# The second mixture's route taken from the raw sum, with the norm applied afterwards

### What does this kernel compute?

```python
h = _layer_norm(ALPHA * h + y, ln_g[i, 0], ln_b[i, 0])
y = _memory_attention(h, mem, mem_wq[i], mem_wk[i], mem_wv[i], mem_wo[i])
h = _layer_norm(ALPHA * h + y, ln_g[i, 1], ln_b[i, 1])
y = _grouped_moe(h, router_w, router_b, w1[i], w3[i], w2[i])
h = _layer_norm(ALPHA * h + y, ln_g[i, 2], ln_b[i, 2])
...
def _grouped_moe(x, router_w, router_b, w1, w3, w2):
    scores = jax.nn.sigmoid((xt @ router_w).astype(jnp.float32))
    biased = scores + router_b.astype(jnp.float32)
    grouped = biased.reshape(n, N_GROUPS, EXPERTS_PER_GROUP)
    group_score = jnp.sum(lax.top_k(grouped, TOP_K)[0], axis=-1)
    group_sel = jnp.argmax(group_score, axis=-1)
...
    _, expert_idx = lax.top_k(masked, TOP_K)
    sel = jnp.take_along_axis(scores, expert_idx, axis=-1)
    gates = sel / jnp.sum(sel, axis=-1, keepdims=True)
...
    for e in range(N_EXPERTS_2):
        hid = jax.nn.silu(xt @ w1[e]) * (xt @ w3[e])
        out = out + gate_dense[:, e, None].astype(xt.dtype) * (hid @ w2[e])
```

### What does the change do?

The last residual sum is made token half by token half, and each half, not yet normalised, is turned and put through the router at once; the gain of the norm is folded into the router's weights. The logits are put right with the mean, the reciprocal deviation and two sums over the router's columns, which are made early in the kernel (two small matmuls beside the feed-forward block). The gather reads the centred rows and scales them by the reciprocal deviation in its selection matrix; the bias of the norm is added as the gathered rows are split. The normalised rows `H`, the scaled copy `XS`, which ScalarE now makes, and the choice of two experts come later: half of `H` before the picks, the rest with the choice in the first turn of the expert loop, between half panels 3 and 4. The splits of the first half panels 1 and 2 also move.

```diff
-FILL_CHOICE = {1: 24, 2: 26}
+FILL_CHOICE = {1: 24, 2: 34}
...
+            pe.wait_ge(S("small_operands_ready"), 1)
+            for i in range(2):
+                last = mm(ps[:, 7, T + 16 * i:T + 16 * (i + 1)], ONES, ROUTER_SUMS[:, i, :], start=True, stop=True)
+            last.then_inc(S("factor_turned"), 1)
...
             def route(k, ready, value, src):
                 if k == 2:
                     turn_by_tokens(src, ready, value)
-                pe.wait_ge(S("router_split"), 1)
+                if k == 2:
+                    keep_busy(10, 0)
                 E, G = MOES[k]["experts"], MOES[k]["groups"]
                 for kc in range(KC):
...
-                keep_busy(FILL_CHOICE[k], 6)
-                pe.wait_ge(S("chosen"), k)
+                keep_busy(FILL_CHOICE[k], 6 if k == 1 else 0)
+                pe.wait_ge(S("chosen"), 2 * k - 1)
...
-                                      (PR_SCALED if k == 1 else PR)[:, tc, :], start=(tc == 0), stop=(tc == 1))
+                            last = mm(ps[:, kc // 2, kc % 2 * P:kc % 2 * P + P], (H if k == 1 else CENTRED)[:, tc, kc * P:(kc + 1) * P],
+                                      PR_SCALED[:, tc, :], start=(tc == 0), stop=(tc == 1))
...
-                        if first and j == 1:
+                        if first and j == (1 if k == 1 else 3):
                             find_rows(0)
...
+                        if isinstance(it, int) and k == 2 and j == 6:
+                            act.wait_ge(S("h_ready"), 6)
+                            A(XS[:, :, :], H[:, :, :], ACT.Copy, scale=ALPHA).then_inc(S("xs_ready"), 1)
...
+            def centred_squares(tc):
+
+                n_["ln"] += 1
+                act.wait_ge(S("mean_ready"), n_["ln"])
+                A(w_(2048, HALVES, D)[:, tc, :], H[:, tc, :], ACT.Square, bias=mean[:, tc:tc + 1], accum_out=ssq[:, tc:tc + 1])\
+                    .then_inc(S("centred_squares"), 1)
+
             first_high(2, 1)
-            layer_norm()
+            centred_squares(0)
             columns_high(None)
+            centred_squares(1)
+            logit_rows(2)
+            root()
             A(table_root, ONES[:, 0:1], ACT.Sigmoid)
-            logit_rows(2)
-            act.wait_ge(S("logits_ready"), 4)
-            A(LG, ps[:, 5, 32:64].rearrange("p (a e) -> p a e", e=16), ACT.Sigmoid).then_inc(S("router_by_act"), 1)
+            act.wait_ge(S("chosen"), 2)
+            A(LG, LG, ACT.Sigmoid).then_inc(S("router_by_act"), 1)
             first_high(2, 2)
             experts(2)
             A(table_root, ONES[:, 0:1], ACT.Sqrt)
...
+            def last_add_by_tokens():
+
+                u = UNIT["Co1"]
+                for tc in range(HALVES):
+                    if tc == 0:
+                        dve.wait_ge(S("sums_ready"), 4)
+                    else:
+                        unit_ready(dve, u)
+                    h = H[:, tc, 512:1024]
+                    add = V.scalar_tensor_tensor(h, h, ALPHA, PAIRS[u % 2][:, tc, :], MUL, ADD, accum_out=halves_sum[:, 2 * tc + 1:2 * tc + 2])
+                    add.then_inc(S("h_updated"), 1)
+                    dve.wait_ge(S("h_updated"), 5 + tc)
+                    n_["ln"] += 1
+                    step(V.tensor_tensor(mean[:, tc:tc + 1], halves_sum[:, 2 * tc:2 * tc + 1], halves_sum[:, 2 * tc + 1:2 * tc + 2], ADD))
+                    V.tensor_scalar(mean[:, tc:tc + 1], mean[:, tc:tc + 1], -1.0 / D, None, MUL).then_inc(S("mean_ready"), 1)
+                    dve.wait_ge(S("mean_ready"), n_["ln"])
+                    if tc == 0:
+                        g = row(gain_row[0])
+                    last = V.scalar_tensor_tensor(CENTRED[:, tc, :], H[:, tc, :], mean[:, tc:tc + 1], brow[:, gain_row[0], :], ADD, MUL)
+                dve.sem_inc(S(f"unit_read{u % 2}"), 1)
+                use_row(gain_row[0], last)
...
-                        if first and j == 4:
+                        if first and k == 2 and j == 4:
+                            second_choice()
+                            pick(0)
+                        if first and j == (4 if k == 1 else 5):
                             first_places()
...
-            layer_norm("h_ready", summed=True)
-
             columns_low(None)
-            V.tensor_scalar(XS[:, :, :], H[:, :, :], ALPHA, None, MUL).then_inc(S("xs_ready"), 1)
+            dve.wait_ge(S("centred_squares"), n_["ln"])
+            V.tensor_scalar(var, ssq, 1.0 / D, LN_EPS, MUL, ADD).then_inc(S("variance_ready"), 1)
+            rsqrt()
+            step(V.tensor_tensor(mean, mean, rstd, MUL))
+            for tc in range(HALVES):
+                last = V.scalar_tensor_tensor(TA[:, tc, :], GAIN_BIAS_ROWS[:, 0:16], mean[:, tc:tc + 1], GAIN_BIAS_ROWS[:, 16:32], MUL, ADD)
+            step(last)
+            dve.wait_ge(S("logits_ready"), 4)
+            for tc in range(HALVES):
+                last = V.scalar_tensor_tensor(LG[:, tc, :], ps[:, 5, 32 + 16 * tc:48 + 16 * tc], rstd[:, tc:tc + 1], TA[:, tc, :], MUL, ADD)
+            last.then_inc(S("chosen"), 1)
             dve.wait_ge(S("router_by_act"), 2)
             step(V.tensor_tensor(BI, LG, rbias.rearrange("p (a n) -> p a n", a=1).broadcast_to([P, 2, 16]), ADD))
             g4 = lambda t: t.rearrange("p a (g m) -> p (a g) m", m=4)
@@ -2813,24 +2883,39 @@
             gs = V0.rearrange("p (a g) -> p a g", g=4)
             first_best(gs, 2, 4, V1[:, 0:2], SEL[:, :, 0:4], TA[:, :, 0:4])
             dve.sem_inc(S("chosen"), 1)
+            bias_row = row(1 - gain_row[0])
+
+            def scale_rows(tc):
+
+                return V.scalar_tensor_tensor(H[:, tc, :], CENTRED[:, tc, :], rstd[:, tc:tc + 1], bias_row, MUL, ADD)
+
+            scale_rows(0)
 
             step(V.tensor_scalar(O1[:, :, 0:4], SEL[:, :, 0:4], -1.0, REMOVED, ADD, MUL))
             step(V.tensor_copy(V0.rearrange("p (a g) -> p a g", g=4), O1[:, :, 0:4]))
             step(V.tensor_tensor(g4(BI), g4(BI), V0.rearrange("p (a n) -> p a n", n=1).broadcast_to([P, 8, 4]), ADD))
             first_picks(2)
+            first_low(2, 1)
+            first_gathered_low(2)
             first_low(2, 2)
-            first_gathered_low(2)
-            first_best(BI, 2, 16, V1[:, 0:2], O0, TA)
-            remove(BI, O0)
-            first_best(BI, 2, 16, V1[:, 0:2], O1, TA)
-            step(V.tensor_tensor(O0, O0, O1, ADD))
-            step(V.tensor_tensor(O0, O0, LG, MUL))
-            step(V.tensor_reduce(V1[:, 0:2], O0, X, ADD))
-            step(V.reciprocal(V1[:, 0:2], V1[:, 0:2]))
-            step(V.tensor_tensor(CB[:, :, 0:16], O0, r3(V1[:, 0:2], 16), MUL))
-            V.tensor_copy(add_at[:, :], SPARE)
-            ranks(2)
-            experts(2, XS)
+
+            def second_choice():
+
+                first_best(BI, 2, 16, V1[:, 0:2], O0, TA)
+                remove(BI, O0)
+                first_best(BI, 2, 16, V1[:, 0:2], O1, TA)
+                step(V.tensor_tensor(O0, O0, O1, ADD))
+                step(V.tensor_tensor(O0, O0, LG, MUL))
+                step(V.tensor_reduce(V1[:, 0:2], O0, X, ADD))
+                step(V.reciprocal(V1[:, 0:2], V1[:, 0:2]))
+                step(V.tensor_tensor(CB[:, :, 0:16], O0, r3(V1[:, 0:2], 16), MUL))
+                V.tensor_copy(add_at[:, :], SPARE)
+                ranks(2)
+                use_row(1 - gain_row[0], scale_rows(1))
+                gain_row[0] = 1
+                dve.sem_inc(S("h_ready"), 2)
+
+            experts(2, XS, second_choice)
```

More of the change, by code:

```diff
@@ L338, in program @@
         PAIRS = [ps[:, 0:2, :], ps[:, 2:4, :]]
+        LN_COLS, GAIN_BIAS_ROWS, ROUTER_SUMS = big_small[:, 584:600], big_small[:, 600:632], w_(8192, 2, 16)
+        CENTRED = w_(8192, HALVES, D)
         HC, CO, SQ = w_(0, KC, PADDED), w_(2304, KC, T), w_(0, KC, T)
@@ L664, in _ @@
                 pool.dma_start(dst, src.partition_broadcast(P)).then_inc(S("small_loaded"), 16)
+            pool.dma_start(LN_COLS, ins["ln_columns"]).then_inc(S("small_loaded"), 16)
             row(0, ins["od_pw2_b"][0].partition_broadcast(P))
@@ L757, in turn_factor @@
             def turn_factor(name):
-                n = 1 + (name == "gate")
-                pe.wait_ge(S("factor_rows"), n)
+                pe.wait_ge(S("factor_rows"), 1 + (name == "gate"))
                 for tc in range(2):
@@ L907, in output @@
                         last.then_inc(S("parts_read"), 1)
+                    return last
                 if tag == "C":
@@ L927, in attention @@
                 output(0, 1, (0, 1))
-                output(1, 1, (0,))
+                last = output(1, 1, (0,))
                 if tag != "C":
@@ L931, in attention @@
                     turn_half(0)
+                else:
+                    last.then_inc(S("sums_ready"), 1)
                 output(1, 1, (1,))
@@ L1224, in fox_sums @@
             def fox_sums():
-                pe.wait_ge(S("fox_log"), 1)
+                pe.wait_ge(S("small_operands_ready"), 2)
```

(57 more changed lines are left out.)

21 lines of the change are left out of this document (9 added, 12 removed).

### What did one profiled run look like?

One profiled execution on the slowest core, in us unless ns is written; L12 is line 12 of the kernel. 1 busy time (PEld: TensorE's weight loads), 2 busy tenths in 40 slices (PEclk: granted clock), 3 DMA queues, 4 the chain that ended last, 5 costly groups with the idle time before them and its releaser, 6 DMA issues. The chain is left out here.

```text
span 2172.7 us, 30889 instructions
## 1 busy us (share of the span) xinstructions
PE 2132.4 (98%) x11990; PEld 1836.0 (85%) x11990; DVE 1705.5 (78%) x1517; ACT 1358.0 (63%) x1163; POOL 96.5 (4%) x109
## 2 busy tenths in 40 slices
PE   8999999999999999999999999999999999999997
PEld 8998999888888888888888888888799888788886
DVE  5755655797588988888888988888866764888887
ACT  5444333536467777777777777777765444577775
POOL 1010000020000000000000000000000000000000
PEclk9999999999999999999999999999999999999999
DMA  9463555574389999999999999999944163699995
GB/s 322 167 179 97 177 198 180 210 213 161 114 300 394 376 394 357 395 373 381 372 382 381 367 387 366 395 357 397 346 167 169 51 225 116 222 378 389 376 377 219
DMA packets 279913, 620.78 MB, mean 286 GB/s; under 512 B 11048, under 2 KB 39920, under 8 KB 279824
## 3 DMA queue, kind: packets, MB, share of 16 engines
q1 hardware_dynamic: 269760, 586.76, 74.0%
q0 software_dynamic: 10064, 32.76, 5.1%
HBM read 603.41 MB, written 12.58 MB: 284 GB/s over the span
## 5 line engine op out<-in xcount | busy, mean ns | idle before, releaser
L2564 DVE TENSOR_TENSOR w_low<-ring,w_high 128x2048 fp32r<-128x2048 f32 x426 | 971.3, 2290 | 130.1 <-ACT w_high L1764 129.0
L1764 ACT ACTIVATE w_high<-ring 128x2048 fp32r<-128x2048 f32 x426 | 815.2, 1917 | 166.9 <-PE ps L851 166.9
L850 PE MATMUL ps<-w_high,parts 128*128 128x512 f32 x1928 | 747.5, 388 | 0.0
L849 PE MATMUL ps<-w_high,parts 128*128 128x512 f32 x1560 | 616.9, 395 | 1.6 <-DVE parts L2244 1.4
L851 PE MATMUL ps<-w_low,parts 128*128 128x512 f32 x1560 | 608.5, 390 | 0.0
L850 PEld LDWEIGHTS ps<-w_high,parts 128*128 128x128 f32 x1928 | 362.5, 188 | 70.3
L1950 DVE TENSOR_TENSOR w_low<-ring,w_high 128x2048 fp32r<-128x2048 f32 (+2 forms) x125 | 280.3, 2255 | 101.7 <-ACT w_high L1485 100.6
L849 PEld LDWEIGHTS ps<-w_high,parts 128*128 128x128 f32 x1560 | 293.1, 188 | 63.9 <-issue 5.9
L851 PEld LDWEIGHTS ps<-w_low,parts 128*128 128x128 f32 x1560 | 292.8, 188 | 62.8
L1485 ACT ACTIVATE w_high<-ring 128x2048 fp32r<-128x2048 f32 (+2 forms) x125 | 235.1, 1885 | 140.1 <-PE ps L851 130.9
L849 PE MATMUL ps<-XT_high,w_high 128*128 128x256 f32 x1088 | 310.9, 286 | 4.7 <-DVE parts L1941 2.9
(11 more groups left out here) (451 smaller groups left out, 1493.1 us busy)
## 6 DMA issues: line engine op xcount, KB each, us to landing
ring<-in_od_moe_gu SPq DMA_DIRECT2D x224, 1024.0 KB, 8.2
ring<-in_od_moe_down SPq DMA_DIRECT2D x112, 1024.0 KB, 8.3
ring<-in_w SPq DMA_DIRECT2D x96, 1024.0 KB, 8.4
ring<-in_ev_ffn_gu SPq DMA_DIRECT2D x22, 1024.0 KB, 6.9
ring<-in_xa_wkv SPq DMA_DIRECT2D x8, 2048.0 KB, 9.2
ring<-in_od_pw_w SPq DMA_DIRECT2D x6, 2048.0 KB, 9.8
ring<-in_w_in SPq DMA_DIRECT2D x6, 2048.0 KB, 8.0
ring<-in_ev_ffn_down SPq DMA_DIRECT2D x11, 1024.0 KB, 5.0
```

The lines of the kernel that those rows point to most:

```text
L849: mm(out_, xh, wh, start=start, stop=False)
L850: mm(out_, xl, wh, start=False, stop=False)
L1764: A(w_high[:, j % SPLITS, :], ring[:, j % NS, :], ACT.Copy).then_inc(moe_sem(k, "high"), 1)
L2564: V.tensor_tensor(w_low[:, j % SPLITS, :], ring[:, j % NS, :], w_high[:, j % SPLITS, :].bitcast(F32), SUB)\
```

### What were the times without the change?

| what | before |
|---|---|
| median of three runs | 2174.74 us |
| the profiled execution: its time, its span | 2174.55 us, 2172.7 us |
| TensorE, VectorE, ScalarE busy over the span | 98%, 78%, 63% |
| last matmul of the attention's output projection starts | 1858.85 us |
| first matmul on an expert's weights starts | 1881.93 us |
| 1905 to 2172 us: TensorE busy, granted clock, DMA | 256.09 us, 0.99, 348 GB/s |

### What happened to the run time?

About level: a run takes 0.2% more time than it did.

| kernel | median, runs | ratio to the kernel before, 95% interval |
|---|---|---|
| before | 2175.58 us, 15 | |
| changed | 2179.54 us, 15 (2177.28 to 2183.8) | 1.002, 1.0012 to 1.0027 |

The changed kernel is 4.0 us slower. Its profiled execution took 2181.03 us with a span of 2179.2 us, against 2174.55 and 2172.7.

The account below looks back on a forecast made before the run. Serial engine steps bound the stretch to the first expert matmul, then TensorE, with VectorE's splits only just in time. Terms -4.3 + 4.5 + 0.5 + 0.6 gave about 1 us slower: 2176 us, range 2170.5 to 2181.

Parts of the forecast that it names:

- The gain ahead of the expert matmuls: Between residual add and first expert matmul: columns split 6 us earlier, scores 4.9 us, first expert matmul 4.3 us earlier.
- The stall at half panel 4: First turn: VectorE's 6.4 us of moved work delays half panel 4's split to 16.1 us, stalling TensorE 4.5 us.
- VectorE without lead: Behind the stall at half panel 4, VectorE runs without lead in its splits, put at 0.5 us lost.
- The work beside the feed-forward block: Extra small operations beside the feed-forward block cost up to 1 us, entered in the sum as 0.6 us.
- The late stores: In the weight stream: 2.5 MB of H and XS stores, 7 us of traffic, make half panels late, stalling TensorE: 2181 us.

### Why was the prediction right in range and direction, and 2.7 us short?

It forecast about 1 us slower, no measurable change, 2176 us with a range up to 2181. The kernel took 2179.54 us, 4.0 us slower (ratio 1.002, 1.0012 to 1.0027), inside the range and at the border of 0.2%. Of the 3.5 us between 2176 and 2179.54 us, 0.8 us belong to the kernel before, whose median over 15 runs was 2175.58 instead of 2174.74 us; the terms of the sum were +1.3 us and the change measured 4.0 us, so they were 2.7 us short.

**The main cause.** VectorE's work was moved from a place where it had time to a place where it had almost none. The change gains 2.9 us before the first expert matmul (19.9 instead of 22.8 us from the end of the output projection) and loses 6.7 us in the first turn (the pass over the first group's 24 half panels) behind it (277.4 instead of 270.7 us to the last split). VectorE's choice of experts, the other half of the normalised rows and the picks, 6.2 us in all, now stand between the splits of half panels 3 and 4 (pieces of 1 MB of weights, counted from 0; 12 matmuls each). Without them VectorE would have waited 1.5 us there for ScalarE's part of half panel 4 (ready at 1890.4 us), its split would have ended 11.0 us after the first expert matmul, and TensorE wanted it at 11.6: 0.6 us to spare. That leaves 6.2 - 1.5 - 0.6 = 4.1 us, and TensorE does start half panel 4 at 15.8 instead of 11.6 us, 4.2 us later. It idled for 4.0 us of it, and the granted clock was then 0.51 for 3.4 us: 1.5 us more. The last 0.95 us of the 6.7 were lost at a wait for a store.

That store leads to a second loss of the same kind: the stores of the rows (2.5 MB) went from the idle time of the queues into the weight stream, and the first scattered store (which adds the outputs of a turn to the sums in memory, and which VectorE waits for in the first turn) stands behind them (issued at 1909.8 instead of 1889.1 us). It is a wait for nothing but order, as in the first turn that store has only spare rows to write to; a kernel that leaves this first one out was not tried. In the changed kernel with its stores early only 1.1 us came back (2178.34 us), which is within noise. With the choice back in its old place and late stores the kernel was 4.3 us slower than the changed one (2184.02 us): the stall was gone, but TensorE stood 6.4 us behind the store, and the start was 2.4 us later. With both undone, and the gather kept at full clock by more transposes of the identity, it took 2173.71 us, 1.8 us under the kernel before, which the interval does not quite separate from it (ratio 0.9992, 0.9983 to 1.0001). The two with early stores store the centred rows instead of the normalised ones, so they compute something else and show only what the times are made of. Either loss covers the other: taken away alone, neither gives back its size. With early stores the stream takes 276.6 us with the choice between half panels 3 and 4, and 271.7 us with it back.

**The gain ahead of the expert matmuls, forecast 4.3 us: right as a mechanism, 2.9 us measured.** Counted from the end of the projection, the columns came 6.3 us earlier (forecast 6), the scores 5.5 us (4.9), the gather 4.6 us (4.3 for the first expert matmul). What was missing is the clock: the gather ran at a granted clock of 0.51 and took 5.47 instead of 3.84 us. With eight more idle transposes ahead of it the gather took 3.84 us and the stretch 18.3 instead of 22.8 us, a gain of 4.5 us. The Trainium skill, "TensorE: Matmul & The Clock Gate", section "Terms", puts the price of such a stretch at its length times the share of clock taken away, which makes an estimate of 1.7 us for 3.4 us at half; the traces show 1.6 us at the gather and 1.5 us behind the stall.

**The stall at half panel 4, forecast 4.5 us: right.** 4.2 us, by the chain that was forecast: VectorE's work between the two splits took 6.2 us, forecast 6.4.

**No term for the clock: the step that failed.** The sum took every duration at full clock, in a change that opens idle gaps on TensorE (0.95 us ahead of the gather, 4.0 us in the stall). The two half-clock stretches cost 3.1 us, more than the 2.7 us that the forecast was short of; the other terms make up the difference (0.2 us more gained and 0.3 us less stalled, 0.4 us less for the early work, 0.45 us more behind the stall). That is how the time is made up, and not what could be had back: with TensorE kept busy in the gaps both stretches went, and the kernel still took 2181.46 us, as TensorE then stood 3.4 us behind the scattered store, with another 3.4 us of half clock behind that.

**VectorE without lead, forecast 0.5 us.** Behind the stall and its clock the first turn lost another 0.95 us, but at VectorE's wait of 2.4 us for the scattered store rather than for lack of lead: the term was near in size for another reason.

**The work beside the feed-forward block, forecast up to 1 us and 0.6 us in the sum.** Timed alone it costs 0.2 us (0.9993 to 1.0011), nothing that can be measured.

**The late stores, named as the strongest way to slower at 5 us.** In the changed kernel they cost 1.1 us, within noise. That it is small, and the outcome inside the range, is luck: the stall covers it. VectorE waits 2.4 us for the scattered store with the stall and 6.5 us without, which fits with TensorE's standstill giving the stores time to land. With the choice back and the gather at full clock they cost 8.1 us (2182.05 us with late stores, 2173.71 us with early ones; +6.4 and -1.8 us against the kernel before). Moving VectorE's wait for the scattered store three half panels later brought back 5.6 us of it. In that run ScalarE waited 13 times for weights that landed late, 13.6 us in all, and with early stores never; that these waits make up the remaining 2.5 us is likely but not measured by itself. The Trainium skill, "DMA: Bandwidth & Descriptors", section "Issuing engines are not separate DMA queues", says that DMAs run on the same 16 engines whichever engine issued them; the traces agree, as weights issued by SyncE landed late in 13 cases with the stores issued by GpSimd in the stream, and in none with them ahead of it.

### What carries over to other kernels?

Work that leaves a serial stretch has to go somewhere: before counting the gain, add up what the receiving engine must now do between two of its deadlines, and count the bytes that move from an idle queue into a full one, and what waits for them in order. When an undo makes things worse, look for the wait that the first one had hidden, and take both away before judging either. And where a change opens idle time on TensorE, put the half-clock stretch that may follow into the sum.

### What was not expected of the hardware?

In the changed kernel a gap of 0.95 us ahead of the gather was followed by a granted clock of 0.51 over it, while the kernel before, with two gaps of 0.97 us around its turn of the rows, kept 1.00. What sets the two apart is not shown. Of the profiled kernels with the changed route, the three without eight more transposes of the identity in that gap all ran the gather at half clock (5.47, 5.47 and 6.73 us), and the five with them all at full speed (3.84 us). A stretch at half clock also occurred among the mixers in some profiles and not in others (at 1576 us in the changed kernel, absent in the same kernel with its stores early), a part that nothing in the change touches; the mean granted clock of single runs of the kernel before ranged from 0.996 to 0.999. Whether such stretches explain all of the wider spread of the changed kernel's times (6.5 us between its fastest and slowest run) stays open.
